# Recurrent gates by halves, square roots put off, scans in pieces, and one weight's low part made earlier

**Profiler page.** How to read it: one execution, slowest core, us unless ns; L and a number is a source line. 1 busy time by engine, 2 the same in 40 slices (tenths; PEclk the granted TensorE clock), 3 DMA queues, 4 the chain that set the end, 5 groups by cost and what they waited for, 6 DMA issues and landing times.

```text
span 1301.4 us, 25300 instructions
## 1 busy us (share of the span) xinstructions
PE 1261.2 (97%) x9537; PEld 1157.9 (89%) x9537; DVE 854.9 (66%) x1595; ACT 671.0 (52%) x1152; POOL 739.5 (57%) x477
## 2 busy tenths in 40 slices
PE   6899999988899999999999999999999999999998
PEld 4777999876766767999999999999999999999998
DVE  6777889889677748577973554555545562644595
ACT  5657888968776766455442333433334336211115
POOL 2242448990242103456587787887878857765620
PEclk8899999999899999999999999999999999999999
DMA  9823116432101126655322253433534269998633
GB/s 340 291 68 75 50 47 212 148 130 81 50 17 34 46 73 226 192 164 152 103 89 65 99 181 133 176 105 124 196 130 165 88 238 319 332 344 332 241 127 131
DMA packets 128298, 198.86 MB, mean 153 GB/s; under 512 B 16839, under 2 KB 100111, under 8 KB 117680
## 3 DMA queue, kind: packets, MB, share of 16 engines
q1 hardware_dynamic: 128032, 193.01, 43.2%
q10 hardware_dynamic: 144, 4.23, 0.8%
HBM read 144.07 MB, written 53.18 MB: 152 GB/s over the span
## 4 chain that ended last, share of the span: by engine, by line
PE 71%; DVE 8%; ACT 5%; POOLq 5%; POOL 3%; DVEq 3%; issue 2%; SPq 1%; ACTq 1%; DMA 1%
PE ps L3548 30%; PE ps L3568 15%; PE ps L3232 2%; PE ps L3246 2%; PE ps L3412 2%; ACT junk L1387 2%; PE ps L3414 2%; PE ps L3413 2%; PE ps L3221 1%; DMA ada_part<-in_ada_w 1%; POOLq L1101 1%; PE ps L3222 1%; DVE junk L2123 1%; DVEq L2673 1%; PE ps L3365 1%
## 5 line engine op out<-in xcount | busy, mean ns | idle before, releaser
L3568 PE MATMUL ps<-input,down_H 128*128 128x258 f32 x1120 | 180.6, 283 | 1.8 <-DVE acc L2821 1.8
L3568 PEld LDWEIGHTS ps<-input,down_H 128*128 128x128 f32 x1120 | 154.5, 190 | 2.4 <-issue 1.4
L3548 PE MATMUL ps<-comb,opH 128*128 128x258 f32 x960 | 154.4, 283 | 0.0
L1195 POOL TENSOR_TENSOR opL<-wsum,opH 128x512 fp32r<-128x512 f32 x80 | 124.0, 1559 | 36.0 <-ACT opH L1723 32.7
L1723 ACT CAST opH<-wsum 128x512 fp32r<-128x512 f32 x80 | 49.6, 621 | 168.0 <-PE ps L3548 114.6
L3548 PEld LDWEIGHTS ps<-comb,opH 128*128 128x128 f32 x960 | 132.7, 190 | 0.0
L3548 PE MATMUL ps<-h2H,opH 128*128 128x258 f32 x640 | 129.0, 283 | 0.3 <-DVE h2L L2678 0.3
L3548 PE MATMUL ps<-h2H,opL 128*128 128x258 f32 x640 | 129.0, 283 | 0.0
L3548 PE MATMUL ps<-h2L,opH 128*128 128x258 f32 x640 | 128.6, 282 | 0.0
L1038 POOL TENSOR_TENSOR wL<-wraw,wH 128x1024 fp32r<-128x1024 f32 x28 | 69.8, 2494 | 87.2 <-ACT wH L1380 86.7
L2821 DVE TENSOR_TENSOR acc<-ps,acc 128x516 f32<-128x516 f32 x112 | 76.6, 694 | 62.0 <-PE ps L3568 61.4
(11 more groups left out here) (528 smaller groups left out, 3535.3 us busy)
## 6 DMA issues: line engine op xcount, KB each, us to landing
down_inputs<-staged SPq DMA_DIRECT2D x35, 1032.0 KB, 4.8
input<-down_inputs SPq DMA_DIRECT2D x35, 1032.0 KB, 6.2
adb<-in_ada_w SPq DMA_DIRECT2D x8, 2048.0 KB, 8.4
wraw<-in_w_out SPq DMA_DIRECT2D x24, 512.0 KB, 4.5
raw<-in_w_gate SPq DMA_DIRECT2D x10, 1024.0 KB, 6.6
raw<-in_w_up SPq DMA_DIRECT2D x10, 1024.0 KB, 5.1
down_block<-in_w_down SPq DMA_DIRECT2D x5, 2048.0 KB, 10.8
ada_part<-in_ada_w SPq DMA_DIRECT2D x3, 2048.0 KB, 15.7
```

The lines of the kernel that those rows point to most:

```text
L1195: pool.tensor_tensor(opL[g % OPS][:], operand(v, p), opH[g % OPS][:].bitcast(F32), ALU.subtract).then_inc(s_wL, 1)
L3548: ins = mm(ps[:, sum_bank(v, p) + h, 0:HC], weight[s][:, k, :], token[:, k, h * HC:(h + 1) * HC], start=begins, stop=ends, skip_group_chec ...
L3568: ins = mm(ps[:, 2 * m + h, 0:HC], weight[:, f, cc], tok[:, f, part, h * HC:(h + 1) * HC], start=(f == 0 and weight is hi and part == 0), ...
```

**Old kernel.**

- time, median of 3 runs: 1303.21 us (1301.89 to 1303.48)
- profiled execution: 1303.42 us, span 1301.4 us
- TensorE matmul busy: 1261.2 us, 97%
- VectorE busy: 854.9 us, 66%
- GpSimd busy: 739.5 us, 57%
- ScalarE busy: 671.0 us, 52%
- granted TensorE clock, mean: 0.987
- TensorE on the chain that ended last: 71%

**Reference program.**

```python
def causal_conv(x, buf, w, b):
    t = x.shape[1]
    xp = jnp.concatenate([buf.astype(x.dtype), x], axis=1)
    y = b
    for i in range(CONV_W):
        y = y + xp[:, i:i + t] * w[i]
    return y, xp[:, xp.shape[1] - (CONV_W - 1):]

def rg_lru(x, h0, w_ra, b_ra, w_ix, b_ix, lam):
    bsz, t, c = x.shape
    xb = x.reshape(bsz, t, LRU_BLOCKS, LRU_BW)
    r = jax.nn.sigmoid(jnp.einsum('btni,nij->btnj', xb, w_ra).reshape(bsz, t, c) + b_ra)
    gi = jax.nn.sigmoid(jnp.einsum('btni,nij->btnj', xb, w_ix).reshape(bsz, t, c) + b_ix)
    log_a = -LRU_C * jax.nn.softplus(-lam.astype(jnp.float32)) * r.astype(jnp.float32)
    a = jnp.exp(log_a)
    inp = jnp.sqrt(-jnp.expm1(2.0 * log_a)) * gi.astype(jnp.float32) * x.astype(jnp.float32)
...
    a_cum, b_cum = lax.associative_scan(combine, (a, inp), axis=1)
    h = a_cum * h0.astype(jnp.float32)[:, None, :] + b_cum
...
def hybrid_layer(x, c, pos, conv_buf, h0, past, lw):
...
    h = modulate(rms_norm(x, lw['ln1_g']), sh1, sc1)
    xr, gr, q, k, v, iq, ik, iw = jnp.split(h @ lw['w_in'], _split_points(), axis=-1)
    xc, conv_new = causal_conv(xr, conv_buf, lw['conv_w'], lw['conv_b'])
    hr, h_last = rg_lru(xc, h0, lw['lru_wa'], lw['lru_ba'], lw['lru_wx'], lw['lru_bx'], lw['lru_lambda'])
    out_a = jax.nn.gelu(gr) * hr
...
    mix = jnp.concatenate([rms_norm(out_a, lw['gn_lru_g']), rms_norm(out_b, lw['gn_att_g'])], axis=-1) @ lw['w_out']
    x = x + g1[:, None, :] * mix
    h2 = modulate(rms_norm(x, lw['ln2_g']), sh2, sc2)
    ff = (jax.nn.silu(h2 @ lw['w_gate']) * (h2 @ lw['w_up'])) @ lw['w_down']
    x = x + g2[:, None, :] * ff
```

**Change tried.**

- The low part of the sixth unit (`low(5)`) is made inside the second convolution on GpSimd instead of after it.
- ScalarE's Tanh and Exp for the decay are done tile by tile instead of for two tiles at once. Those of the first tile no longer wait for the third convolution. The Square of the second tile comes after the evacuation (gelu) of unit 6, and the buffers of the squares change, so that `gate_i(3)` no longer waits for VectorE's product.
- All four Sqrt come behind the last gates, with the first key transposes; `rooted` on VectorE follows them. The gelu of unit 7 has a wait for VectorE's second `rooted`, since one of the roots uses its target.
- `scan` is split into two parts, and the first tile's scan moves from the front into the attention; the parts stand at steps 8 to 13, where scans 1 to 3 stood whole at 8, 9 and 11. The fourth tie group moves into the attention too, at steps 0 to 4, and the fifth and sixth are shifted. Key pages are loaded in another order, since they use the buffers that the scans free.

The offsets of some buffers, moved by 64 bytes, are left out:

```diff
@@ -93,7 +93,7 @@
 PHASE_HEADS = ((NH, NH + NKV), (0, NH // 2), (NH // 2, NH))
 ROW_BIT = (19, 23, 26, 29)
 UNIT_BIT = (20, 22, 25, 28, 31, 32, 32, 32)
-SCAN_AT = {8: 1, 9: 2, 11: 3}
+SCAN_AT = {8: ((0, 0),), 9: ((0, 1),), 10: ((1, 0),), 11: ((1, 1), (2, 0)), 12: ((2, 1),), 13: ((3, 0), (3, 1))}
 PLACE_STEP = (2, 1)
 ROOT_STEP = 6
 MIX_ORDER = ((0, 0), (1, 0), (0, 1), (1, 1), (2, 0), (2, 1))
@@ -102,9 +102,9 @@
 F_TOPK = 0x43800000
 KEY_CONSTS = (31, 16, 1, 65535, -1, -2147483648, 0x7FFFFFFF, 1 << 23, F_TOPK)
 CONVERT_AT = (0, 2, 4, 5, 8, 11, 14)
-EARLY_TIES = 4
+EARLY_TIES = 3
 EARLY_W = P * (FIRST_SEL + EARLY_TIES)
-TIE_AT = ((2, 4, 5, 6), (6, 7, 10, 10), (12, 12, 13, 13))
+TIE_AT = ((0, 2, 3, 4), (5, 6, 7, 7), (8, 9, 10, 10), (12, 12, 13, 13))
 LAST_CHUNKS = ((0, 256), (256, 256), (512, 256), (768, 264))
 LAST_ORDER = (0, 3, 1, 2)
 Y_ORDER = (0, 1, 7, 8, 6, 2, 3, 4, 5)
@@ -270,7 +270,7 @@
         rstd = sb("rstd", [P, ALLT, NH + NKV])
         nb = sb("nb", [P, NLG])
         psum_r = sb("psum_r", [P, NLG])
-        pinv = sb("pinv", [P, NLG])
+        pinv = keyL[:].rearrange("p a n -> p (a n)")[:, 0:NLG].bitcast(F32)
         dsm = sb("dsm", [64, 8])
         iwc = sb("iwc", [32, 8])
         iwb = sb("iwb", [32, NB])
...
@@ -369,10 +369,12 @@
         cmask = at("cmask", [P, 2 * P], RP + 35840)
         pdg = [at(f"inverse_diagonal{i}", [P, GRP, P], off) for i, off in enumerate((RH + 63488, RP + 36864))]
         ga = [at(f"decay{c}", [P, NTOK], RING + 4128 * c) for c in range(LT)]
-        spare = [at(f"spare{i}", [P, NTOK], RING + 28768 + 4128 * i) for i in range(2)]
+        spare = [at(f"spare{i}", [P, NTOK], RING + 28832 + 4128 * i) for i in range(2)]
+        root2 = at("root2", [P, NTOK], RING + 16512)
         root3 = at("root3", [P, NTOK], RP + 33920)
-        gi = (spare[0][:], root3[:], spare[0][:], gel[:, 3, :])
-        gt = (spare[1][:], gel[:, 3, :], spare[1][:], root3[:])
+        gi = (spare[0][:], root3[:], root3[:], spare[0][:])
+        gt = (spare[1][:], gel[:, 3, :], root2[:], spare[0][:])
+        squared_decay = (spare[0][:], root3[:], root3[:], root3[:])
         csum = at("conv_sum", [P, NTOK], RP + 29760)
         late_eq = at("late_eq", [P, NKEY], IPG + 8256)
         late_pre = at("late_pre", [P, NKEY], IPG + 12384)
@@ -801,10 +803,10 @@
             sp.dma_start(o["k_sample"][0].rearrange("b t k d -> (b t) (k d)"),
                          qk[0:NB, NTT, NH * HD:QK]).then_inc(s_kvst, 16)
             sp.wait_ge(s_un, NU_LRU)
-            for b in (6, 7):
+            pages(kpg, "cache_k", s_pg, 7)
+            sp.wait_ge(s_gx, 9)
+            for b in (6, 3):
                 pages(kpg, "cache_k", s_pg, b)
-            sp.wait_ge(s_gx, 9)
-            pages(kpg, "cache_k", s_pg, 3)
             for c, b in enumerate((1, 2, 0)):
                 sp.wait_ge(s_lh, c + 1)
                 pages(kpg, "cache_k", s_pg, b)
@@ -1099,6 +1101,8 @@
                     pool.drain()
                     pool.tensor_tensor(acc, acc, tmp, ALU.add)
                     pool.drain()
+                    if (c, i) == (1, 2):
+                        low(5)
                     if (c, i) == (2, 1):
                         low(7)
                 pool.tensor_scalar(new, new, cw[3], None, ALU.mult)
@@ -1127,7 +1131,6 @@
             pool.drain().then_inc(s_qkr, 1)
             low(4)
             conv(1)
-            low(5)
             low(6)
             last_inputs(LT - 1)
             pool.drain().then_inc(s_xc, 1)
@@ -1433,20 +1436,14 @@
 
             def decay_squared(c, gated):
                 act.wait_ge(s_gx, gated)
-                A(gi[c], ga[c][:], ACT.Square).then_inc(s_a2, 1)
+                A(squared_decay[c], ga[c][:], ACT.Square).then_inc(s_a2, 1)
 
             def root(c):
                 act.wait_ge(s_lu, c + 1)
                 A(gt[c], gt[c], ACT.Sqrt).then_inc(s_lq, 1)
 
-            def decays(c0):
-                act.drain()
-                for c in (c0, c0 + 1):
-                    A(gt[c], ga[c][:], ACT.Tanh, scale=nsp[:, 1, c:c + 1])
-                act.drain()
-                for c in (c0, c0 + 1):
-                    decayed(c)
-                act.drain()
+            def decay_tanh(c):
+                A(gt[c], ga[c][:], ACT.Tanh, scale=nsp[:, 1, c:c + 1])
 
             for u in range(NU_LRU - 3):
                 if unit_bit(u) >= KEY_BITS:
@@ -1459,23 +1456,39 @@
             act.wait_ge(s_wL, 8)
             gate_r(1)
             gate_i(1)
+            act.drain()
+            decay_tanh(0)
+            act.drain()
+            decayed(0)
+            act.drain()
+            decay_squared(0, 2)
             act.wait_ge(s_xc, 4)
-            decays(0)
-            decay_squared(0, 2)
-            decay_squared(1, 3)
+            decay_tanh(1)
+            act.drain()
+            decayed(1)
+            act.drain()
             A(dsm[:, 7:8], consts[0:64, C_ONE:C_ONE + 1], ACT.Gelu_apprx_tanh)
             unit_evac(6)
-            root(0)
-            root(1)
+            decay_squared(1, 3)
             A(dsm[:, 7:8], consts[0:64, C_ONE:C_ONE + 1], ACT.Sigmoid)
             gate_r(2)
+            act.wait_ge(s_lu, 2)
             gate_i(2)
             gate_r(3)
+            gate_i(3)
+            act.drain()
+            decay_tanh(2)
+            act.drain()
+            decayed(2)
+            act.drain()
+            decay_squared(2, 4)
             act.wait_ge(s_gx, 5)
-            gate_i(3)
-            decays(2)
-            decay_squared(2, 6)
-            decay_squared(3, 7)
+            decay_tanh(3)
+            act.drain()
+            decayed(3)
+            act.drain()
+            act.wait_ge(s_lu, 3)
+            decay_squared(3, 5)
             def keys_high(i, bank, evacuated):
                 nc.scalar.copy(kT[:, :, 0, 2 * i * P:2 * (i + 1) * P],
                                ps[:, bank, :].rearrange("p (k t) -> p k t", k=NKV)).then_inc(evacuated, 1)
@@ -1520,13 +1533,16 @@
 
 
             first_keys_high(0)
-            root(2)
+            root(0)
             first_keys_high(1)
             q_high(0)
+            root(1)
+            first_keys_high(2)
+            root(2)
             root(3)
-            first_keys_high(2)
             q_evac(0)
             A(dsm[:, 7:8], consts[0:64, C_ONE:C_ONE + 1], ACT.Gelu_apprx_tanh)
+            act.wait_ge(s_gx, 7)
             unit_evac(7)
             q_evac(1)
             q_high(1)
@@ -2214,7 +2230,7 @@
 
             def root_input(c):
                 dve.wait_ge(s_a2, c + 1)
-                stt(gt[c], gi[c], 1.0, gt[c], ALU.add, ALU.mult).then_inc(s_lu, 1)
+                stt(gt[c], squared_decay[c], 1.0, gt[c], ALU.add, ALU.mult).then_inc(s_lu, 1)
 
             def rooted(c):
                 dve.drain()
@@ -2303,12 +2319,15 @@
             def last_keys_low():
                 dve.wait_ge(s_bte, keys_item() + 1)
                 keys_low(3, 4 + keys_item() % 2)
-            def scan(c):
+            def scan(c, part):
 
                 a, h = ga[c], conv_out(c)
-                V.tensor_tensor(a[:, T:NTOK], a[:, T:NTOK], stT[:, c:32:4], ALU.mult)
-                V.tensor_tensor_scan(h[:, 0:T], a[:, 0:T], h[:, 0:T], 0.0, ALU.mult, ALU.add)
-                dve.drain()
+                if part == 0:
+                    dve.wait_ge(s_gx, 1 + LT + c + 1)
+                    V.tensor_tensor(a[:, T:NTOK], a[:, T:NTOK], stT[:, c:32:4], ALU.mult)
+                    V.tensor_tensor_scan(h[:, 0:T], a[:, 0:T], h[:, 0:T], 0.0, ALU.mult, ALU.add)
+                    dve.drain()
+                    return
                 V.tensor_tensor(h[:, T:NTOK], h[:, T:NTOK], a[:, T:NTOK], ALU.add)
                 V.tensor_copy(lasts[:, c:c + 1], h[:, T - 1:T])
                 dve.drain()
@@ -2335,6 +2354,8 @@
                 if n > AHEAD:
                     last = n - AHEAD - 1
                     dve.wait_ge(s_bt, rows_item(last, tile_of(last)) + 1)
+                if g == NLG - 1:
+                    dve.wait_ge(s_gx, 1 + 2 * LT)
                 bias = score[:, S_OFF[i]:S_OFF[i] + w] if i >= FIRST_SEL else cmask[:, 2 * P - w:]
                 src = ps[:, 2 * (g % 2):2 * (g % 2) + 2, :].rearrange("p b n -> p (b n)")[:, 0:w]
                 V.tensor_tensor_reduce(lg[g % NLG][:, 0:w], src, bias, -SCALE, 3.0e38, ALU.add, ALU.min,
@@ -2399,23 +2420,20 @@
             root_input(0)
             root_input(1)
             ties(2)
-            rooted(0)
-            rooted(1)
             ada_row_late(ADA_1 + 6)
-            dve.wait_ge(s_lev, 6)
-            scan(0)
             gated(2)
             gated(3)
-            ties(3)
             root_input(2)
             root_input(3)
             ada_row_late(ADA_1 + 7)
             first_keys_low(0)
-            rooted(2)
+            rooted(0)
             first_keys_low(1)
             q_low(0)
+            rooted(1)
+            first_keys_low(2)
+            rooted(2)
             rooted(3)
-            first_keys_low(2)
```

(12 more changed lines are left out.)

**Predicted.** TensorE was taken to bound the kernel. From 1303.2 us, 4.1 us won up to the first logits was subtracted and 1.3 us of new waits added, giving 1300.4 us, range 1297.8 to 1303.8.

**Effect.** Run time went up by 1.1%.

| | before | after |
|---|---|---|
| time, median | 1303.35 us (1301.89 to 1305.57) | 1318.43 us (1317.95 to 1318.76) |
| ratio to before, 95% interval | | 1.0113 (1.0099 to 1.0126) |
| profiled execution: time, span | 1303.42, 1301.4 us | 1317.95, 1316.0 us |
| first logits of the attention | 335.23 | 330.81 |
| first key page turned (decoding) | 477.88 | 471.57 |

A forecast was written before the change was run, and what follows sets the result against it.

The forecast's parts named there:

- the front's gain: Ahead of attention: the first logits start near 331.1 us instead of 335.2, so 4.1 us won.
- new waits for VectorE: In attention: the first scan and fourth tie group, added to VectorE's load, cost 1.3 us of new waits.
- The delay of the output weights: Late attention: last scan holds back weight loads; with late VectorE masks over 6 us, time 1306; slower by over 0.2%: 0.10.
- the row that VectorE copies behind its own convolution: Sixth unit in the front: products need this row, copied 276.40 to 277.16, so only 0.2 of 2.6 us is gained.
- The front by halves: Before attention: halved decays and later roots remove TensorE's 3.30 us wait; eighth unit starts near 309.8 instead of 314.4.

**Why the prediction was wrong.**

The forecast was 1300.4 us, a gain; the kernel took 1318.43, a loss of 15.1 us.

**The main cause.** The change moves the last of the four scans from attention step 11 to step 13, and SyncE's loads of key and value pages wait for that scan. Behind the scan SyncE has eight groups of eight page loads to issue, and behind those the first output weights. Before the change those groups took from 436.20 to 490.05 us, 53.9 us or 6.7 for each group. The weights thus followed the scan, whose recurrence starts at 429.44 before and 445.54 after: issued at 490.05 before and at 505.80 after, 15.75 us later. Moving nothing but that scan to step 13 in the kernel before cost 20.7 us (1325.12 against 1304.39). Leaving the scans of the changed kernel and only issuing three groups of value pages ahead of the last scan took it from 1318.43 to 1296.91 us, and TensorE's wait from 19.1 to 0.96. With all four scans whole and done by step 11 the weights were issued at 491.38 and the wait was gone too.

**How 15.75 us of delay became a wait of 19.1.** Before, the first weight was issued at 490.05, and the quickest of the first three took 4.7 us to land, so it was there at most 2.5 us ahead of ScalarE's rounded copy of it at 497.22; after, it took 4.2 us. After, the copy began at 510.05, 12.8 us later. The kernel came to that place 6.2 us earlier, so the gain of all earlier stages was only added to the wait: 12.8 + 6.2 = 19.0, against a measured wait of 19.05 on ScalarE and 19.11 on TensorE. Behind the wait the products ran at the lower clock level for a part (mean granted clock 0.71 in 513 to 524), eight page turns in 1.97 us instead of 1.09, and the rest of that stage took 10.6 us (513.38 to 523.97) instead of the 7.7 (495.28 to 503.00) of the run with the value pages issued earlier. So the projection is late by 19.1 + 2.9 - 6.3 = 15.7 us. ScalarE's order passed the wait on to the decoding, but the projection itself had no weight either: GpSimd made the first low part only at 511.18 to 513.52, while the run with earlier loads began the projection at 503.00.

**The step that failed.** The sum of the forecast had two terms, the front's gain and new waits for VectorE. The delay of the output weights was named as the way in which the kernel could be slower, at "over 6 us together" with VectorE's masks and a time of 1306. So the mechanism was seen, but it stood at nothing in the sum and was mis-sized beside it: the weights came 15.75 us later and TensorE waited 19.1 us for it. The trace of the kernel before had what was needed: two steps of some 11 us for the scan's move, less what the kernel gains before it; 53.9 us of issue behind the scan; and at most 2.5 us of slack at ScalarE's copy.

**The low part of the sixth unit: the row was foreseen, the clock behind it was not.** I expected 0.2 of the possible 2.6 us from making that low part earlier, since the row that VectorE copies behind its own convolution came next. The trace after the change shows that wait in place of the one for GpSimd:

```profile
275.94 1.06 PE L3136 MATMUL ps<-consts,mrowb 128*128 128x9 f32 x8 [2.41 <-DVEq L2185]
276.93 3.55 PE L3130 MATMUL ps<-adb,cT 128*32 128x512 f32 x16
```

The row's products start 16.70 us after those of the row before it (259.24), against 16.80 before the change: 0.1 us gained. But the sixteen products behind them took 3.55 us instead of 1.92, at the lower of the two clock levels for a part, as the windows view of 275 to 280 shows, before and after. Its third number from the end is the mean granted clock, 1.00 before and 0.71 after:

```profile
275.00:280.00 5.00, 5.00 (x41) 3.67 (x39) 3.91 (x17) 1.56 (x5) 4.83 (x2) 1.00 0.00 0
275.00:280.00 5.00, 4.06 (x24) 1.56 (x24) 3.78 (x19) 1.66 (x5) 4.85 (x3) 0.71 0.00 0
```

So the first gate products start 21.16 us after those of the earlier row (280.40 after 259.24), where before it was 19.54 (280.13 after 260.59): this step lost 1.6 us instead of winning 0.2. In the two other traces with the low part inside the convolution the distance is 20.79 and 20.76 us, and 19.49 where only the last scan was moved in the kernel before. One run speaks against a fixed price: with the low part put back beside the earlier value pages the distance is 20.87, as the clock fell behind the wait for the low part (0.67 in 265 to 270, where the kernel before had 1.00). Why it fell there and not in the kernel before stays open.

**The front by halves: right in mechanism, and worth a little more than forecast.** I forecast that with the decays done by halves and the roots put off TensorE's wait of 3.30 us for the last gates would go, that the eighth unit would begin near 309.8 and the first logits come 4.1 us earlier, at 331.1. The eighth unit began at 309.64, the wait went and the slow products with it, and the logits came at 330.81. The hit in absolute time is in part luck: 1.35 us of that lead was there at 260 us, ahead of all that is changed, as the row copies' products start at 259.24 instead of 260.59, and in another run with the same front they start at 260.64. From the first gate products to the first logits the kernel took 55.1 us before (280.13 to 335.23) and 50.4 after (280.40 to 330.81), so the halves and the roots gave 4.7 us. With the 1.6 us lost ahead of the gates, 3.1 are left. One table load that a tile-by-tile order might have added does not appear:

```profile
292.52 1.16 ACT L1435 ACTIVATE decay<-decay,nsp 128x1032 f32<-128x1032 f32 x1
294.45 1.07 ACT L1439 ACTIVATE spare<-decay 128x1032 f32<-128x1032 f32 x1 [0.77 <-DVE xr L2229]
295.42 1.14 ACT L1446 ACTIVATE gel<-decay,nsp 128x1032 f32<-128x1032 f32 x1
296.63 1.16 ACT L1435 ACTIVATE decay<-decay,nsp 128x1032 f32<-128x1032 f32 x1
```

These are Exp, Square, Tanh, Exp with no load between. The Trainium skill, in "ScalarE: Activation LUTs", section "Table sets: the hidden batching unit", lists tanh in the set whose anchor is exp, and the trace agrees.

**New waits for VectorE in attention: wrong in sign.** I expected 1.3 us of new waits from the first scan and the fourth tie group. From the first logits to the first key page the kernel took 140.76 us after and 142.65 before, 1.9 us less, with more VectorE work in it. The longest wait for a mask was 2.10 us, at 405.27, behind the first whole scan of that stretch; behind the first piece of a scan it is now 1.20. That pieces and their spread matter is shown by the run with the same work packed as whole scans at steps 8 to 11: there this stretch took 148.97 us and the kernel 1304.97. That they alone gave the 1.9 us is not shown, as the tie groups were moved with them.

What stays open beside this: how much of the 4.7 us of the front is due to the halves and how much to the roots put off; they were not run apart.

**What to carry to other kernels.**

When work moves later on one engine, look up who waits for it on the queue that issues loads, and follow that queue to its end: all loads behind the waiting one move too, and what they feed may stand 50 us further on. Compare that move with the slack at the first use, and count every gain made in between against the slack. If a late event frees a buffer, put only the loads that need that buffer behind it. And when a wait is moved from one place to another, read what the granted clock does behind the new place, since that can cost more than the wait gave back.

**What the runs showed of the hardware.**

- Issuing can be dearer than moving: eight page loads of 64 KB, with their addresses read from a table, held SyncE for 6.7 us, 0.84 for each load. One such load landed in 1.8 to 1.9 us (median) while the next were being issued, and the DMA engines were busy only 27% of 453 to 505, where SyncE issued one group of page loads after another, so the issue and not the moving set the pace. The Trainium skill says in "DMA: Bandwidth & Descriptors", section "Issuing engines are not separate DMA queues", that issue from several engines saves only the sequencer's time to start a DMA, which is usually small beside the DMA. In this stretch SyncE's time for the loads is more than three times that in which the DMA engines are busy, so the measurement decides.
- The same VectorE work of four scans cost TensorE 8.2 us more in four steps than in pieces over six (148.97 against 140.76 us), of which 4.0 us are waits for masks more (5.2 against 1.2 us in 395 to 445) and the granted clock was 0.87 instead of 1.00 in 400 to 440.
- Much the same wait was followed by a lower clock in one place and not in another. Behind the wait of 2.4 to 2.5 us for the row, with its few narrow products, the granted clock of 275 to 280 was 0.71 and 0.73 in two traces, and in a third it was 0.90 and then 0.76 in 280 to 285; behind the wait of 2.6 us for the low part it stayed at 1.00 in two traces and fell to 0.67 in one.
